# Gated linear attention in steps of four heads, both directions in turn

### Which function is being tuned?

```python
def gla_chunk_scan(q, k, v, g, s0):      # GLA_HEADS = 4, GLA_DK = 64, GLA_DV = 128, GLA_CHUNK = 64
    ...
    def step(s, blk):
        qc, kc, vc, gc = blk
        b = jnp.cumsum(gc, axis=2)
        o = jnp.einsum('bhtk,bhkv->bhtv', qc * jnp.exp(b), s)
        diff = b[:, :, :, None, :] - b[:, :, None, :, :]
        decay = jnp.exp(jnp.where(lower_tri, diff, -jnp.inf))
        att = jnp.einsum('bhtk,bhsk,bhtsk->bhts', qc, kc, decay)
        o = o + jnp.einsum('bhts,bhsv->bhtv', att, vc)
        b_end = b[:, :, -1:, :]
        s = jnp.exp(b_end[:, :, 0, :, None]) * s + jnp.einsum('bhsk,bhsv->bhkv', kc * jnp.exp(b_end - b), vc)
        return s, o
    s_fin, o = lax.scan(step, s0, (chunks(q), chunks(k), chunks(v), chunks(g)))
    ...

def gla_bidirectional(lat, ctx):
    ...
    oc_f, sc_f = gla_chunk_scan(qc, kc, vc, gc[0], s0)
    oc_b, sc_b = gla_chunk_scan(rev(qc), rev(kc), rev(vc), rev(gc[1]), s0)
    ol_f, _ = gla_chunk_scan(ql, kl, vl, gl[0], sc_f)
    ol_b, _ = gla_chunk_scan(rev(ql), rev(kl), rev(vl), rev(gl[1]), sc_b)
    return ol_f + rev(ol_b), oc_f + rev(oc_b)
```

### What does the change do?

One step is now all four heads of one chunk, and the two directions alternate step by step in one block. The scores of the even heads go to one PSUM bank and those of the odd heads to another, and the loops put a product of an even head (partitions 0 to 63) beside one of an odd head (64 to 127). The state is one tile of 128 partitions for two heads; its update sums go to 64 partitions for each head, with 64 key columns as weights where there were 128. The mask, the output and the copy of keys each take one wide instruction for four heads, the state update two. The sums and transposes of each direction's last chunk, whose state nobody reads, are left out. State, keys and masked scores lie in the space of H. The scores run one step ahead, in one pair of banks. The removed lines are those of the kernel above and are mostly cut here.

```diff
-def gla_chunks(core, z, GV, GO, bufs, rates, state, keys, att):
+def gla_chunks(core, GV, GO, bufs, rates, space):
     nc, f = core.nc, core.flags
...
     NCH = T // P
...
+    views = [[b[:, :].rearrange("p (a t) -> p a t", a=2) for b in bufs[z]][2:] for z in range(2)]
+    orders = [4, 5, 0, 1, 2, 3], [5, 4, 3, 2, 1, 0]
+    masks = core.const("causal_st"), core.const("anti_st")
+    steps = [(z, n, orders[z][n]) for n in range(NCH) for z in range(2)]
+    N = len(steps)
+    touched = {}
+    for i, (z, n, c) in enumerate(steps):
+        touched.setdefault(c, []).append(i)
+    state = space[:, 0:4 * P].rearrange("p (z a v) -> p z a v", z=2, a=2)
+    keys = space[:, 4 * P:8 * P].rearrange("p (s a v) -> p s a v", s=2, a=2)
+    att = space[:, 8 * P:20 * P].rearrange("p (s g a t) -> p s g a t", s=3, g=2, a=2)
+    def rows_of(h):
+        return slice(64 * (h % 2), 64 * (h % 2) + 64)
+    with nc.Block("gla") as block:
         @block.tensor
         def _(pe):
             def scores(i):
...
+                z, n, c = steps[i]
+                EQ, EK0, EK1, QB, KE = views[z]
+                if i:
+                    pe.wait_ge(f["weighted"].sem, f["weighted"].value(i))
+                for a in range(2):
+                    for half, EK in enumerate((EK0, EK1)):
+                        for g in range(2):
+                            rows = rows_of(g)
+                            last = pe.matmul(core.bank(g, P, 64, P * a + 64 * half),
+                                             EK[rows, a, c * P:(c + 1) * P],
+                                             EQ[rows, a, c * P + 64 * half:c * P + 64 * half + 64], start=True,
+                                             stop=True)
+                            if a == 1 and half == 1:
+                                last.then_inc(f["scored"].sem, 1)
+                if n == NCH - 1:
+                    return
+                if i:
+                    pe.wait_ge(f["copied"].sem, f["copied"].value(i))
+                for a in range(2):
+                    last = pe.transpose(core.bank(2, P, P, P * a), KE[:, a, c * P:(c + 1) * P],
+                                        core.const("ident"))
+                last.then_inc(f["turned"].sem, 1)
+            def updates(i):
+                z, n, c = steps[i]
+                if n == NCH - 1:
+                    return
+                pe.wait_ge(f["copied"].sem, f["copied"].value(i + 1))
+                if i:
+                    pe.wait_ge(f["added"].sem, f["added"].value(i))
+                for a in range(2):
+                    for g in range(2):
+                        rows, h = rows_of(g), 2 * a + g
+                        pe.matmul(core.psum[rows, 3, P * a:P * a + P],
+                                  keys[:, i % 2, a, rows], GV[:, c, h * P:(h + 1) * P], start=True, stop=True)\
+                            .then_inc(f["summed"].sem, 1)
             def values(i):
...
+                z, n, c = steps[i]
+                QB = views[z][3]
                 pe.wait_ge(f["weighted"].sem, f["weighted"].value(i + 1))
                 if i >= 2:
                     pe.wait_ge(f["emptied"].sem, f["emptied"].value(i - 1))
...
                 if n:
...
+                    pe.wait_ge(f["added"].sem, f["added"].value(i - 1))
+                for h in range(4):
+                    a, g, rows = h // 2, h % 2, rows_of(h)
+                    out = core.bank(4 + 2 * (i % 2) + g, P, P, P * a)
+                    last = pe.matmul(out, GV[:, c, h * P:(h + 1) * P], att[:, i % 3, g, a, :], start=True, stop=n == 0)
+                    if n:
+                        last = pe.matmul(out, state[rows, z, a, :], QB[rows, a, c * P:(c + 1) * P], start=False,
+                                         stop=True)
                 last.then_inc(f["attended"].sem, 1)
...
+            scores(0)
+            for i in range(N):
+                if i + 1 < N:
+                    scores(i + 1)
+                updates(i)
+                values(i)
         @block.scalar
         def _(act):
...
+            for i in range(N - 2):
+                act.wait_ge(f["turned"].sem, f["turned"].value(i + 1))
+                if i >= 2:
+                    act.wait_ge(f["summed"].sem, f["summed"].value(4 * (i - 1)))
+                act.activation(keys[:, i % 2, :, :].rearrange("p a v -> p (a v)"),
+                               core.bank(2, P, 2 * P), ACT.Copy).then_inc(f["copied"].sem, 1)
         @block.vector
         def _(dve):
             def masked(i):
...
+                dve.wait_ge(f["scored"].sem, f["scored"].value(2 * i + 2))
                 if i >= 3:
                     dve.wait_ge(f["attended"].sem, f["attended"].value(i - 2))
...
+                mask = masks[steps[i][0]].rearrange("p (g a t) -> p g a t", g=1, a=1).broadcast_to([P, 2, 2, P])
+                ps = core.psum[:, 0:2, 0:2 * P].rearrange("p g (a t) -> p g a t", a=2)
+                dve.tensor_tensor(att[:, i % 3, :, :, :], mask, ps, ALU.mult).then_inc(f["weighted"].sem, 1)
+            def updated(i):
+                z, n, c = steps[i]
+                if n == NCH - 1:
+                    return
+                dve.wait_ge(f["summed"].sem, f["summed"].value(4 * i + 4))
+                u = core.bank(3, P, 2 * P)
+                if n == 0:
+                    last = dve.tensor_copy(state[:, z, :, :].rearrange("p a v -> p (a v)"), u)
+                else:
+                    dve.wait_ge(f["attended"].sem, f["attended"].value(i + 1))
+                    for a in range(2):
+                        last = dve.scalar_tensor_tensor(out=state[:, z, a, :], in0=state[:, z, a, :],
+                                                        scalar=rates[z][:, 1, a * NCH + c:a * NCH + c + 1],
+                                                        in1=u[:, P * a:P * a + P], op0=ALU.mult, op1=ALU.add)
+                last.then_inc(f["added"].sem, 1)
             def out(i):
...
+                z, n, c = steps[i]
                 dve.wait_ge(f["attended"].sem, f["attended"].value(i + 1))
...
+                dst = GO[:, :, c * P:(c + 1) * P].rearrange("p (a g) t -> p g a t", g=2)
+                ps = core.psum[:, 4 + 2 * (i % 2):6 + 2 * (i % 2), 0:2 * P].rearrange("p g (a t) -> p g a t", a=2)
+                if touched[c][0] == i:
                     last = dve.tensor_copy(dst, ps)
                 else:
+                    dve.wait_ge(f["emptied"].sem, f["emptied"].value(touched[c][0] + 1))
                     last = dve.tensor_tensor(dst, dst, ps, ALU.add)
                 last.then_inc(f["emptied"].sem, 1)
...
+            masked(0)
+            for i in range(N):
+                if i + 1 < N:
+                    masked(i + 1)
+                updated(i)
+                out(i)
+    for k, count in (("scored", 2 * N), ("weighted", N), ("attended", N), ("emptied", N), ("turned", N - 2),
+                     ("copied", N - 2), ("summed", 4 * (N - 2)), ("added", N - 2)):
+        f[k].advance(count)
 def even_layer(core):
...
             go_flat = GO[:, :, :].rearrange("p h t -> p (h t)")
             bufs = [[go_flat[:, 0:n], go_flat[:, n:2 * n]] + folded[z] for z in range(2)]
             rates = [tmp(f"rates{z}", [P, 4, 2 * T // P]) for z in range(2)]
-            state = tmp("state", [P, 4, P])
-            keys = tmp("keys", [P, 2, P])
-            att = tmp("att", [P, 3, P])
             jobs = feature_jobs(core, "ev3", parts) + token_jobs(core, "ev4", T // P, 0, 512)
             to = [GR[:, a, t0:t0 + tn] for a in range(4) for t0, tn in parts] + [GV[:, t, :] for t in range(T // P)]
             project_beside_decays(core, jobs, to, *(gla_decays(core, z, GQ, GK, LR, gate_w, bufs[z], rates[z])
                                                     for z in range(2)))
-            for z in range(2):
-                gla_chunks(core, z, GV, GO, bufs[z], rates[z], state, keys, att)
+            gla_chunks(core, GV, GO, bufs, rates, core.H[:, :, :].rearrange("p k t -> p (k t)"))
             core.lent = 0
         with ExitStack() as inner:
```

More of the change, by code:

```diff
@@ L1535, in project_beside_decays @@
         f[name].advance(count)
-def gla_chunks(core, z, GV, GO, bufs, rates, state, keys, att):
+def gla_chunks(core, GV, GO, bufs, rates, space):
     nc, f = core.nc, core.flags
-    _, _, EQ, EK0, EK1, QB, KE = (b[:, :].rearrange("p (a t) -> p a t", a=2) for b in bufs)
     NCH = T // P
[L1544 to L1548, removed]
+    views = [[b[:, :].rearrange("p (a t) -> p a t", a=2) for b in bufs[z]][2:] for z in range(2)]
[12 more added lines that the diff above has]
+    with nc.Block("gla") as block:
         @block.tensor
@@ L1567, in values @@
             def values(i):
-                n, c, h = steps[i]
-                a, rows = h // 2, slice(64 * (h % 2), 64 * (h % 2) + 64)
-                v = GV[:, c, h * P:(h + 1) * P]
+                z, n, c = steps[i]
+                QB = views[z][3]
                 pe.wait_ge(f["weighted"].sem, f["weighted"].value(i + 1))
```

(17 more changed lines are left out.)

### What did one profiled run look like?

One profiled execution on the slowest core, in us unless ns is written; L12 is line 12 of the kernel. 1 busy time (PEld: TensorE's weight loads), 2 busy tenths in 40 slices (PEclk: granted clock), 3 DMA queues, 4 the chain that ended last, 5 costly groups with the idle time before them and its releaser, 6 DMA issues. The chain is left out here.

```text
span 2998.7 us, 27965 instructions
## 1 busy us (share of the span) xinstructions
PE 2693.0 (90%) x9664; PEld 1422.2 (47%) x9665; DVE 1005.2 (34%) x2328; ACT 649.5 (22%) x1403; POOL 265.8 (9%) x421
## 2 busy tenths in 40 slices
PE   8998798999999999987899997759997889949995
PEld 3446454444444344444564774434444447524443
DVE  1102652011366477312518322311113246231113
ACT  2211573000011100022623002301111327321110
POOL 0000120000100000000100000031111003121101
PEclk9996899999999999998999559979998989979997
DMA  4623100222144444400000003449723100048933
GB/s 166 173 74 123 33 16 3 81 84 84 56 196 168 191 173 169 186 36 29 1 1 0 1 3 123 196 162 366 270 91 117 46 1 2 1 176 317 368 128 119
DMA packets 53120, 339.62 MB, mean 113 GB/s; under 512 B 9002, under 2 KB 11932, under 8 KB 35598
## 3 DMA queue, kind: packets, MB, share of 16 engines
q1 hardware_dynamic: 32430, 274.43, 24.4%
q0 software_dynamic: 13088, 36.85, 3.5%
q10 hardware_dynamic: 7488, 26.84, 2.2%
HBM read 296.80 MB, written 40.24 MB: 112 GB/s over the span
## 5 line engine op out<-in xcount | busy, mean ns | idle before, releaser
L189 PE MATMUL banks<-H,ring 128*128 128x512 f32 (+3 forms) x1840 | 764.1, 573 | 31.9 <-ACT H L230 18.0
L189 PEld LDWEIGHTS banks<-H,ring 128*128 128x128 f32 (+1 forms) x1840 | 350.8, 191 | 436.5 <-issue 421.6
L189 PE MATMUL banks<-gate_up_w,H 128*128 x800 | 354.2, 596 | 0.0
L189 PEld LDWEIGHTS banks<-gate_up_w,H 128*128 128x128 f32 x800 | 149.5, 192 | 168.7 <-issue 168.6
L189 PE MATMUL banks<-hidden,ring 128*128 128x512 f32 x512 | 221.8, 594 | 1.6 <-PEq L358 1.6
L189 PE MATMUL banks<-down_w,hid_t 128*128 x400 | 180.0, 593 | 2.0 <-DVE hid_t L2253 2.0
L189 PEld LDWEIGHTS banks<-hidden,ring 128*128 128x128 f32 x512 | 96.9, 190 | 126.0 <-issue 126.0
L2246 DVE TENSOR_TENSOR hid<-silu_a,banks 128x256 f32<-128x256 f32 x50 | 21.1, 422 | 327.4 <-ACT silu_a L2315 228.5
L189 PE MATMUL banks<-ring,H 128*128 128x128 f32 (+3 forms) x480 | 121.2, 415 | 2.6 <-PEq L535 2.6
L423 DVE SCALAR_TENSOR_TENSOR mlp_down_scaled<-ring,silu_c,mlp_down_scaled 128x512 f32<-128x512 f32 x168 | 121.6, 766 | 3.0
L189 PEld LDWEIGHTS banks<-down_w,hid_t 128*128 128x128 f32 x400 | 76.0, 190 | 97.0 <-issue 97.0
(11 more groups left out here) (384 smaller groups left out, 3246.9 us busy)
## 6 DMA issues: line engine op xcount, KB each, us to landing
ring<-in_weights SPq DMA_DIRECT2D x70, 2048.0 KB, 10.0
gate_up_w<-in_experts SPq DMA_DIRECT2D x32, 2048.0 KB, 13.6
down_w<-in_experts SPq DMA_DIRECT2D x32, 1024.0 KB, 9.4
y_rows<-H ACTq DMA_DIRECT2D x50, 512.0 KB, 9.2
bias_tables<-bias_table SPq DMA_DIRECT2D x1, 6400.0 KB
h_rows<-rt_rows SPq DMA_DIRECT2D x10, 512.0 KB, 5.5
bias_tiles<-bias_tables SPq DMA_DIRECT2D x12, 256.0 KB, 2.9
X<-in_xT SPq DMA_DIRECT2D x4, 512.0 KB, 6.6
```

What stands on the lines that cost most here:

```text
L189: last = pe.matmul(out, lhsT, rhs, start=n == 0, stop=n == len(pairs) - 1)
```

### How long did it take before?

| | |
|---|---|
| median of 3 runs | 3004.16 us (3003.93 to 3006.94) |
| profiled execution, its time | 3000.43 us |
| profiled execution, its span | 2998.7 us |
| TensorE matmuls, busy in the span | 2693.0 us (90%) |
| VectorE, busy in the span | 1005.2 us (34%) |
| mean granted TensorE clock | 0.922 |
| first score product of this stage, start | 1650.45 us |
| last output sum of this stage, start | 1796.2 us |
| mask of one head, 128x128, VectorE, mean | 288 ns |
| state update of one head, 64x128, VectorE, mean | 346 ns |
| VectorE on 128x512 elements elsewhere (L423), mean | 766 ns |

### What was expected?

TensorE at half clock was taken to bound the stage. About 3 us in each of twelve steps, scaled to 29, plus 3 for last chunks and 1 for the block boundary gave 33 us saved: 2971 us, range 2912 to 2985.

### What happened to the run time?

Run time went down by 3.0%.

The changed kernel takes 2915.14 us (median of 4, 2912.39 to 2918.32) against 3005.55 us for the kernel before (median of 4): a ratio of 0.9699, 95% interval 0.9682 to 0.9716, so 90 us less. The prediction was 2971 us, and its range ran from 2912 to 2985.

The account below looks back on a forecast made before the run.

Parts of the forecast that it names:

- the rival: In the changed stage, denser work raises the clock to full: about 60 us instead of 147, kernel 2918; four in ten.
- What bounds the stage, TensorE: In the stage changed, TensorE sets the end: busy for 73.29 of 74 us at granted clock 0.50.
- The overlap of products on different halves of the array: In a four-head step, alternate halves overlap: eight sum instructions 1.0 us instead of 2.9, 16 score instructions 3.0 from 4.2.
- Little waiting for VectorE in spite of one pair of score banks: In each step, VectorE's wide mask, sums and output take about 2.3 us behind longer products, leaving few waits.
- The size at half clock: Over the stage at half clock, a four-head step takes 10.1 us for 13; 33 us saved in all.
- The sum of 3 us in each of twelve steps: In the stage's twelve steps, about 3 us saved in each, scaled to the measured stage as some 29.
- The clock: In the changed stage, the granted clock stays at half, the 1.2 GHz level; held likelier at six to four.

### Why was the prediction wrong?

The forecast was 33 us less at half clock, 2971 us, with the rise to full clock as the rival at four in ten and 2918 us. The rival came: 2915 us, 90 less. Counted in this order, of the 87 us by which the stage shrank, about 51 come from a TensorE stream with less waiting in it and 36 from the clock. The split is an estimate: with the scores' halves taken apart the stage once ran at half clock but for its first 2 us and took 106.9 us, which less 12 x 0.91 us for the overlap of the scores gives 96, against 147 before and 60 with the change. Some 3 of the 51 are the sums and transposes left out of the last chunks (2 x 1.06 and 2 x 0.61 us at half clock).

**What bounds the stage, TensorE: right.** It was busy for 99% of the windows read, before and after.

**The overlap of products on different halves of the array: right.** Sixteen short score instructions take 1.97 us at half clock in turn and 2.88 with one half wholly behind the other; four heads' sums take 1.06 us at half clock, where 1.0 was forecast. The Trainium skill, "TensorEngine Tiling (Array Packing)", section Tiling Modes, says that different tiles can load weights and multiply in parallel; the trace agrees, 1.97 against 2.88 us.

**Little waiting for VectorE in spite of one pair of score banks: right.** TensorE's only wait on it in the changed stage is 0.4 us, once.

**The size at half clock: too small, 33 us for about 51.** The scores of a step of four heads were put at 3.0 us and took 1.9; its two transposes were put at 0.3 us and took 0.6. The sum of 3 us in each of twelve steps was then cut to 29 without a reason in any row. The forecast also took each product at its distance of 0.72 to 0.73 us as if that were its own length. In it are 0.30 us for a change of height, that is, between products of 64 and of 128 rows, since two products of the same height follow each other in 0.43. The forecast has no term for these changes, and they are the largest. Four heads changed height sixteen times before and eight times after, which is 2.4 of the 4.4 us between 13 us and the 8.6 estimated for the changed step at half clock; the overlap of the scores is 0.9, that of the sums 0.7 (4 x 0.43 less 1.06). These shares are estimates. Putting the key sum ahead of the state product in the old kernel, which halves these changes and lets the state product run beside the next head's scores, shortened the stage to 112 us at half clock and the kernel from 3001.96 to 2975.19 us. The same page and section of the Trainium skill say that "Changing tiling mode (not just tile) drains the TensorE"; the 0.30 us agree.

**The clock: the step that failed.** It was argued that "the half clock has held through a stretch that was 99% busy", so that half clock was likelier, at six to four. But the busy share counts these stalls as work, and so could not tell a thin stream from a dense one. After the change the granted clock went from 0.50 to 1.00 about 8 us into the stage and stayed there. Both kernels enter the stage at full clock, behind 3.4 us in which TensorE is idle, and lose it within 1.5 us; only the new one regains it. The runs show two separate things:

- *Raised:* in every rise seen in this stage without extra products in front, TensorE was in or just behind the opening chunk, whose heads have no state product and so fewer changes of height. The changed kernel rose there in its profile, 8 us in, and its four times lie within 6 us of each other. With the scores' halves apart the same code stayed at half clock once (2958.86 us) and rose four times (2930 to 2933 us). The old kernel with the scores of two heads issued together and their halves in turn stayed low in one block and rose in the other, so overlapping scores alone do not decide it. With the scores' halves apart the rise of the changed kernel is a matter of chance; with them in turn it came in all four of its executions, by their mean clocks of 0.941 to 0.944.
- *Held:* when 16 large products in front of the old kernel's stage had brought the clock up, it fell to 0.50 right after the first two state products, and the kernel took 3015 us (median of 10) against 3008. With the key sum ahead of the state product in every head, or with the scores of two heads issued together, the first block stayed at full clock behind the same products, all its 31 or 34 us, in one execution of each. Either edit was enough there, and the change contains the like of both. Each of them both saves changes of height and lets halves overlap, so the two were not told apart.

So the main cause of the 90 us is a denser stream of products. Halving the changes of height and overlapping the halves are worth most of the 51 us at half clock, and the other 36 us come from the clock, which went from 1.2 back to 2.4 GHz under the new stream and stayed, where under the old one it did neither. The Trainium skill, "TensorE: Matmul & The Clock Gate", Part 1, has the throttled clock as the default, released by activity. The rise under a denser stream agrees with that in direction. But the old kernel stood at 0.50 for some 145 us with TensorE 99% busy, so the busy share of the profile is not this activity.

That the rival's time was met this closely is in part luck. It put the stage at about 60 us, which is what half of 10.1 us in each of twelve steps comes to, and 60.4 were measured. Two errors cancel in that: at half clock a step would have taken about 8.6 us (an estimate) and not 10.1, and full clock did not halve it, but brought it to 5.13, a factor of 1.7.

Not shown: whether fewer changes or the overlap is what counts for the hold; how much of it comes from the sums on 64 columns, the wide masks, the alternation of directions or the single block, none of which was run alone; and why one run of the same code rises and another does not. The single block is an open rival of its own: in the three old kernels with a denser order, which had kept full clock through the first block, it fell within 3 us of the boundary between the two blocks, and came back in only one of them.

### What carries over to other kernels?

Where a stage runs at half clock with TensorE "busy", compare the distances between products with those of the same shape behind a neighbour of the same height: the difference is stall, and it can hide in the busy time. Group products by height (the rows that they use), and put products on different halves of the array beside each other; price such a change at half and at full clock, and ask of the opening and of the steady steps separately whether the clock rises and whether it stays. Time it several times, as one run near the edge can differ from the next by 26 us.

### What did the runs show of the hardware?

- A change between products of 64 and of 128 rows costs 0.30 us at half clock (0.73 between two changes, 0.43 without) and 0.20 at full clock (0.42 against 0.22).
- Full clock shortened a value or state product from 0.73 to 0.42 us where heights change, by a factor of 1.7 and not 2; where heights stay the same it went from 0.43 to 0.22.
- Halves need not alternate matmul by matmul to overlap: two and two took the same 0.60 us for eight score instructions as in turn; four and four hardly overlapped (1.53 against 1.04 us from start to start at full clock for sixteen).
- The granted clock can fall from 1.00 to 0.50 with no idle time on TensorE: in the old kernel behind 16 large products it was busy for all of the 11 us in which the clock went, as heads without a state product gave way to heads with one.
- The same order of products ran in one block at 0.50 for 57 us and in the next at 1.00 for 29 us.
